# Moving the first down-projection load of each expert behind the next expert's gate/up loads

## Chip, cores and metric

The kernel runs on one core of one Trainium2 chip. The metric is the device time of one execution in microseconds (us), median of several runs.

## What is computed

A trunk of two layers. Each layer mixes tokens (attention, a gated delta net and an HGRN2 scan) and then runs an expert-choice feed-forward network: each of 16 experts picks its best tokens (64 of the 512 latent tokens, and in layer 0 also 32 of the 256 context tokens), and runs them through three weight matrices in float32. The change concerns this last part only:

```python
N_EXPERTS = 16
D_EXPERT = 1408
...
    aff = jax.nn.softmax(jnp.einsum('btd,de->bte', h, router).astype(jnp.float32), axis=-1)
    top_w, top_i = lax.top_k(jnp.swapaxes(aff, 1, 2), cap)
    bidx = jnp.arange(b)[:, None, None]
    xe = h[bidx, top_i]
    a = jnp.einsum('becd,edf->becf', xe, w_gate)
    u = jnp.einsum('becd,edf->becf', xe, w_up)
    y = jnp.einsum('becf,efd->becd', jax.nn.silu(a) * u, w_down) * top_w[..., None].astype(h.dtype)
    return jnp.zeros_like(h).at[bidx, top_i].add(y)
```

With a model width of 1024, the gate, up and down matrices of one expert have 1408 x 1024 numbers each, 17.3 MB together. They are used once.

## The kernel before

Each engine has its own instruction list, written by hand, and they meet through semaphores. In the expert stage:

- SyncE (SP) issues all weight loads, in one queue (`sp_experts`). Gate and up weights come as 8 "pairs" k=0..7 of an expert, each two copies of 704 KB (k=0..3 from the gate matrix, 4..7 from the up matrix). There are four buffers; pair k goes to `gu[k % 4]`. So a load of pair k waits (L1680) until PE has used the pair that lay there, four pairs back. The down weights lie in one buffer `down` with 11 row blocks, loaded by three copies `downs(e, n)`: blocks 0-3 and 4-7 (2 MB each) and 8-10 (1.5 MB). Each waits (L1693) until PE has used these blocks of the previous expert.
- ScalarE (ACT) rounds each weight tile to a "high" part (`high`, L1947) in a ring of four buffers. VectorE (DVE) subtracts it from the tile and gives the "low" part (`low`, L2096). A step p stands for one tile: p=0..5 are pairs k=2..7 of this expert, p=6 and 7 are k=0 and 1 of the next one, p=8..15 are eight groups of down blocks (`DOWN_GROUPS`: 0-1, 2-3, 4-5, then single blocks).
- TensorE (PE) multiplies by both parts and counts each finished step in the semaphore `used`. Its order in `expert` is: k=2 to k=7, next k=0, `turn_h` (it transposes the product of gate and up; L1893 in layer 0, L1873 in layer 1), next k=1, and the eight down groups. So two pairs of the next expert are used before the downs of this one.
- VectorE's order is fixed in `dve_experts`, and it carries out one instruction after the other. In layer 0: low parts of steps 2 to 8, then the product silu(gate)*up (L2146) that `turn_h` waits for, then the low part of step 9, and so on. In layer 1: low parts 2 to 8, the copy of the middle part of "up" (L2130) that `turn_h` waits for from its fifth block on, the low part 9, and the product (L2135). The low part of step 8, the first down group, stands in both ahead of what `turn_h` needs. It needs the high part of step 8, and that the copy `downs(e, 0)`.
- ScalarE makes the high parts 6, 7, 8 and, in layer 0, 9 before it serves `turn_h`'s results.
- GpSimd (POOL) gathers the tokens of later experts and adds the results to the output by indirect DMA, once each per expert.

The loop of `sp_experts` runs over experts 1 to 14; expert 0 and the end are written out.

Of the kernel before, what the change touches and what calls it, by code (L numbers as in the profile page):

```python
# [29 lines left out]
NE, FF = 16, 1408  # L30
# [24 lines left out]
PAIRS = 8  # L55
# [4 lines left out]
def out_tiles(layer):  # L60

    return range(NT_CTX if layer == DEPTH - 1 else 0, NT)
# [78 lines left out]
def trunk_program(nc, t):  # L141

    ctx = ExitStack()
    with ctx:
# [354 lines left out]
        def sync_program(sp):  # L499
            for layer in range(DEPTH):  # L500

                for g, (src, n) in enumerate(loads(layer)):
                    k = layer * LOADS + g
                    if k >= WRING:
                        sp.wait_ge(wfree.sem, k - WRING + 1)
                    if g == N_MOD + len(GROUPS):

                        sp.wait_ge(houtv.sem, houtv.n(layer, 2 * len(out_tiles(layer))))
                    if layer and g == 0:

                        sp.wait_ge(used.sem, used.n(layer - 1, USES * NE))
                    if g == 2:
                        for r in range(2):
                            sp.dma_start(modrow[r:r + 1, :], t["b_mod"][layer:layer + 1, :]).then_inc(bmod.sem, 16)
                    sp.dma_start(wst[k % WRING][:, :, 0:n], src.rearrange("(f p) n -> p f n", p=P)) \
                        .then_inc(wload[k % WRING].sem, 16)
                sp_experts(sp, layer)
            sp.wait_ge(x_out.sem, x_out.n(DEPTH - 1, 16))
            sp.wait_ge(scat.sem, scat.n(DEPTH - 1, 16 * NE))
# [1154 lines left out]
        def sp_experts(sp, layer):  # L1674
            wg, wu, wd = t["moe_w_gate"], t["moe_w_up"], t["moe_w_down"]

            def gate_up(e, k):
                if not isinstance(e, int) or e > 0:
                    sp.wait_ge(used.sem, e * USES + used.n(layer, k - 3 if k >= 6 else k - 11))
                    sp.sem_inc(gu_free.sem, 1)  # L1680
                elif k >= 4:
                    sp.wait_ge(used.sem, used.n(layer, k - 3))
                for part in range(2):
                    m, row = divmod(2 * k + part, KT)
                    src = (wg, wu)[m][layer, bass.ds(e, 1), row * P:(row + 1) * P, :].rearrange("e p n -> p (e n)")
                    sp.dma_start(gu[k % 4][:, part * FF:(part + 1) * FF], src).then_inc(guld[k % 4].sem, 16)

            def downs(e, n):
                r0, r1 = 4 * n, min(4 * n + 4, FT)
                if not isinstance(e, int) or e > 0:  # L1690
                    last = max(d for d, (a, _) in enumerate(DOWN_GROUPS) if a < r1)
                    sp.wait_ge(used.sem, e * USES + used.n(layer, LEAD + PAIRS + last + 1 - USES))
                    sp.sem_inc(down_free.sem, 1)  # L1693
                src = wd[layer, bass.ds(e, 1), r0 * P:r1 * P, :].rearrange("e (r p) n -> p (e r) n", p=P)
                sp.dma_start(down[:, r0:r1, :], src).then_inc(dld[n].sem, 16)


            sp.wait_ge(wov.sem, wov.n(layer, 2 * len(out_tiles(layer))))
            for k in range(4):
                gate_up(0, k)  # L1700

            sp.wait_ge(logit.sem, logit.n(layer, 1))
            for n in range(3):
                downs(0, n)
            for k in range(4, PAIRS):
                gate_up(0, k)
            for k in range(6):
                gate_up(1, k)
            with sp.Fori(1, NE - 1) as e:
                downs(e, 0)  # L1710
                gate_up(e, 6)
                gate_up(e, 7)
                gate_up(e + 1, 0)
                gate_up(e + 1, 1)
                downs(e, 1)
                downs(e, 2)
                for k in range(2, 6):
                    gate_up(e + 1, k)
            downs(NE - 1, 0)
            gate_up(NE - 1, 6)  # L1720
            gate_up(NE - 1, 7)
            downs(NE - 1, 1)
            downs(NE - 1, 2)

        def expert_shape(layer):

# [510 lines left out]
```

## Time and profile before

| | |
|---|---|
| median of 3 runs | 3978.73 us (3953.91 to 3982.98) |
| profiled execution | 3982.98 us |
| its span, first to last instruction | 3981.2 us |
| PE busy, share of the span | 82% |
| DVE busy | 58% |
| ACT busy | 44% |
| mean granted TensorE clock | 0.862 |
| HBM read | 656.44 MB |

The expert stage of layer 0 lies between about 1150 and 2050 us of the span, that of layer 1 between about 3100 and 3981 us. Engine shares are means over the whole span, and PE's busy time is partly modelled. A timeline row has the start in us, the duration in us (of a run of merged instructions, from the first to the last), the engine and line, what it writes and reads, how many, and in brackets how long the engine stood idle before it and what ended that. "DMA to landing" is the time from the issue of a copy to the arrival of all its data.

### The profile page before, as it was taken

The page shows a single profiled execution, that of the slowest core. Times are in us where ns is not written, and L with a number is a line of the kernel's source. Part 1 is how long each engine was busy: PE and PEld are TensorE (multiplying, and loading weights), DVE is VectorE, ACT ScalarE, POOL GpSimd, SP SyncE. Part 2 cuts the span into 40 slices and gives each one's busy share as a digit, 9 for nine tenths or more (in the row PEclk, how much of TensorE's full clock was granted, in tenths as well). Part 3 has the DMA queues.
Part 4 walks back from the last instruction along what each step waited for, and adds up shares of the span by engine and source line. Part 5 has one row for each costly group of instructions (what it writes and reads, how often), then busy time and mean ns, then how long its engine had stood idle before and what let it go on. Part 6 is the DMA issues. An engine that isn't in the chain of part 4 may idle for free.

```text
span 3981.2 us, 59293 instructions
## 1 busy us (share of the span) xinstructions
PE 3252.4 (82%) x24115; PEld 2354.0 (59%) x24115; DVE 2300.3 (58%) x2989; ACT 1743.7 (44%) x2289; POOL 359.8 (9%) x100
## 2 busy tenths in 40 slices
PE   6899977757849888988888999787667688888887
PEld 1465766756436666666642566677553566666665
DVE  0150565586256767677741043656773677877777
ACT  1112531232146667666740114322232576777676
POOL 0000000000011111111100000000000212222112
PEclk9999976856979999999999999788568788888888
DMA  7210000001357888889865110000014589888886
GB/s 253 99 59 21 1 2 2 3 2 44 123 200 290 307 332 316 305 315 340 315 246 201 43 53 1 1 3 3 2 44 158 203 329 356 320 332 314 319 330 248
DMA packets 180705, 680.24 MB, mean 171 GB/s; under 512 B 15436, under 2 KB 25760, under 8 KB 180384
## 3 DMA queue, kind: packets, MB, share of 16 engines
q1 hardware_dynamic: 166088, 637.81, 42.3%
q0 software_dynamic: 6144, 20.98, 2.3%
q10 hardware_dynamic: 8283, 18.67, 1.2%
q8 instruction: 151, 2.47, 0.3%
q14 instruction: 39, 0.31, 0.0%
HBM read 656.44 MB, written 20.97 MB: 170 GB/s over the span
## 4 chain that ended last, share of the span: by engine, by line
PE 60%; DVE 16%; DMA 9%; issue 7%; ACT 6%; ACTq 1%; SPq 0%; DVEq 0%; POOL 0%; PEldq 0%
PE ps L718 13%; PE ps L1835 11%; PE ps L1865 10%; DMA gu<-in_moe_w_gate 6%; PE ps L1290 5%; PE ps L1635 4%; ACT hi L1947 3%; DVE gu_lo L2096 3%; PE ps L657 3%; PE ps L973 2%; DMA arena<-in_w_mod 2%; PE ps L1873 1%; DVE down_lo L2096 1%; PE ps L951 1%; PE ps L964 1%
## 5 line engine op out<-in xcount | busy, mean ns | idle before, releaser
L2096 DVE TENSOR_TENSOR gu_lo<-gu,hi 128x2816 fp32r<-128x2816 f32 x256 | 782.0, 3086 | 346.3 <-ACT hi L1947 322.5
L1947 ACT ACTIVATE hi<-gu 128x2816 fp32r<-128x2816 f32 x256 | 643.4, 2550 | 210.3 <-DMA gu<-in_moe_w_up 148.4
L1835 PE MATMUL ps<-hi,xsplit 128*96 128x512 f32 (+3 forms) x2304 | 606.7, 412 | 75.0 <-ACT hi L1947 57.4
L1835 PEld LDWEIGHTS ps<-hi,xsplit 128*96 128x96 f32 (+1 forms) x2304 | 429.4, 192 | 198.9 <-ACT hi L1947 66.3
L718 PE MATMUL ps<-arena 128*128 128x512 f32 (+2 forms) x1536 | 503.4, 488 | 7.1 <-PE ps L718 4.3
L2096 DVE TENSOR_TENSOR down_lo<-down,hi 128x1024 fp32r<-128x1024 f32 (+1 forms) x256 | 410.6, 1621 | 130.6 <-ACT hi L1947 130.4
L1835 PE MATMUL ps<-gu_lo,xsplit 128*96 128x512 f32 (+3 forms) x1536 | 403.8, 401 | 45.3 <-DVE gu_lo L2096 45.3
L1947 ACT ACTIVATE hi<-down 128x1024 fp32r<-128x1024 f32 (+1 forms) x256 | 347.7, 1375 | 171.5 <-PE ps L1865 119.8
L718 PEld LDWEIGHTS ps<-arena 128*128 128x128 f32 x1536 | 289.7, 190 | 212.3 <-issue 187.0
L1835 PEld LDWEIGHTS ps<-gu_lo,xsplit 128*96 128x96 f32 (+1 forms) x1536 | 283.1, 190 | 138.9 <-DVE gu_lo L2096 74.4
L2176 POOL DMA_INDIRECT arena<-xn_rows,row_of x32 | 53.2, 1662 | 2152.4 <-DVE row_of L2087 2147.7
L625 ACT ACTIVATE arena<-ps 128x256 f32<-128x256 f32 (+3 forms) x132 | 49.5, 403 | 434.8 <-PE ps L718 434.8
L1290 PE MATMUL ps<-arena 64*64 64x64 f32 (+1 forms) x6080 | 208.8, 225 | 31.2 <-DVE arena L1071 21.6
L1290 PEld LDWEIGHTS ps<-arena 64*64 64x64 f32 x6080 | 198.6, 137 | 39.4 <-DVE arena L1071 24.4
L657 PE MATMUL ps<-arena,condT 128*2 128x512 f32 x384 | 173.6, 606 | 48.5 <-DMA arena<-in_w_mod 24.6
L2198 POOL DMA_INDIRECT out<-arena,row_of x16 | 150.7, 9416 | 656.3 <-DVE arena L2110 656.3
L1565 PE MATMUL ps<-arena 64*64 64x64 f32 x2688 | 130.7, 315 | 85.5 <-DVE arena L1446 85.5
L1565 PEld LDWEIGHTS ps<-arena 64*64 64x64 f32 x2688 | 122.6, 219 | 93.5 <-issue 55.8
L1873 PE MATMUL ps<-const,arena 128*128 128x64 f32 x704 | 120.4, 344 | 58.6 <-ACT arena L1975 39.5
L2198 POOL DMA_INDIRECT x_rows<-arena,row_of x16 | 105.5, 6596 | 669.1 <-DVE arena L2116 669.1
L1873 PEld LDWEIGHTS ps<-const,arena 128*128 128x128 f32 x704 | 115.8, 256 | 67.7 <-issue 43.3
L657 PEld LDWEIGHTS ps<-arena,condT 128*2 128x2 f32 x384 | 31.3, 86 | 189.6 <-issue 124.7
(290 smaller groups left out, 4396.6 us busy)
## 6 DMA issues: line engine op xcount, KB each, us to landing
gu<-in_moe_w_gate SPq DMA_DIRECT2D x256, 704.0 KB, 13.6
gu<-in_moe_w_up SPq DMA_DIRECT2D x256, 704.0 KB, 5.9
down<-in_moe_w_down SPq DMA_DIRECT2D x64, 2048.0 KB, 12.6
arena<-in_w_mod SPq DMA_DIRECT2D x24, 2048.0 KB, 8.0
down<-in_moe_w_down SPq DMA_DIRECT2D x32, 1536.0 KB, 17.7
arena<-in_w_in SPq DMA_DIRECT2D x6, 2048.0 KB, 7.9
arena<-in_w_out SPq DMA_DIRECT2D x4, 2048.0 KB, 10.3
arena<-in_w_in SPq DMA_DIRECT2D x4, 1536.0 KB, 6.7
```

What stands on the lines that cost most here:

```text
L657: ins = nc.tensor.matmul(ps[0:2, g % 2, :], lhsT=cT[:, f, :], rhs=w[:, f, :], start=(f == 0), stop=(f == KT - 1))
L718: ins = nc.tensor.matmul(out, lhsT=lhs, rhs=rhs, start=(f == 0), stop=(f == KT - 1))
L973: ins = nc.tensor.matmul(ps[:, unit_bank(n, kv), 0:HD], lhsT=probT[kv][:, kt * P:(kt + 1) * P], rhs=vtok[:, kt, kv * HD:(kv + 1) * HD], st ...
L1290: ins = nc.tensor.matmul(ps[HB[par], bank, c0 + width * h:c0 + width * (h + 1)], lhsT=lhs[HB[par], i, h, :], rhs=rhs(par, h), start=True, ...
L1565: ins = nc.tensor.matmul(ps[HB[c % 2], 2 * (n % 3) + hb, c // 2 * HD:c // 2 * HD + HD], lhsT=a, rhs=b, start=True, stop=True)
L1635: ins = nc.tensor.matmul(ps[:, u % 6, :], lhsT=yT[:, f, i * P:(i + 1) * P], rhs=w[:, f, :], start=(f == 0), stop=(f == KT - 1))
L1835: ins = nc.tensor.matmul(ps[0:lhs.shape[1], 3 * m + b, 0:n], lhsT=lhs, rhs=w[:, c0 + 512 * b:c0 + 512 * b + n], start=(row == 0 and stage ...
L1865: ins = nc.tensor.matmul(ps[0:lhs.shape[1], y_bank + half, :], lhsT=lhs, rhs=w[:, c0:c0 + 512], start=(ft == 0 and stage == 0 and n == 0), ...
L1873: nc.tensor.matmul(ps[:, 6 + ft // 8, (ft % 8) * CAP_L:(ft % 8 + 1) * CAP_L], lhsT=source[:, ft * P:(ft + 1) * P], rhs=cst("ident64"), sta ...
L1947: nc.scalar.activation(hi_part(p, is_last), whole(p), ACT.Copy).then_inc(hi_a.sem, 1)
L2096: nc.vector.tensor_tensor(lo_part(p), whole(p), hi_part(p, is_last).bitcast(F32), ALU.subtract) \
L2198: nc.gpsimd.indirect_dma_start(out=table, out_offset=bass.IndirectOffsetOnAxis(ap=row_of[0:rows_e, e:e + 1].bitcast(U32), axis=0), in_=ye[ ...
```

## The change

Only the order in which SyncE issues the loads of an expert changes. Before, for expert e in the loop: down copy 0; pairs 6 and 7 of e; pairs 0 and 1 of e+1; down copies 1 and 2; pairs 2 to 5 of e+1. After: pairs 2 to 7 of e; pairs 0 and 1 of e+1; down copies 0, 1 and 2. The sequence of gate/up pairs is the same in both, and so is the place of down copies 1 and 2 within it; down copy 0 goes from behind pair 5 of its expert to behind pair 1 of the next expert, in front of down copy 1. The copies, their sizes, their waits and the other engines' lists stay. In the last expert, down copy 0 moves from ahead of pairs 6 and 7 to behind them.

```diff
             for k in range(4, PAIRS):
                 gate_up(0, k)
-            for k in range(6):
-                gate_up(1, k)
+            gate_up(1, 0)
+            gate_up(1, 1)
             with sp.Fori(1, NE - 1) as e:
-                downs(e, 0)
-                gate_up(e, 6)
-                gate_up(e, 7)
+                for k in range(2, PAIRS):
+                    gate_up(e, k)
                 gate_up(e + 1, 0)
                 gate_up(e + 1, 1)
-                downs(e, 1)
-                downs(e, 2)
-                for k in range(2, 6):
-                    gate_up(e + 1, k)
-            downs(NE - 1, 0)
-            gate_up(NE - 1, 6)
-            gate_up(NE - 1, 7)
-            downs(NE - 1, 1)
-            downs(NE - 1, 2)
+                for n in range(3):
+                    downs(e, n)
+            for k in range(2, PAIRS):
+                gate_up(NE - 1, k)
+            for n in range(3):
+                downs(NE - 1, n)
```

## Rows read from the trace of the kernel before

**Rows 1.** The page: busy us, share of the span and instructions of each engine.

```profile
PE 3252.4 (82%) x24115; PEld 2354.0 (59%) x24115; DVE 2300.3 (58%) x2989; ACT 1743.7 (44%) x2289; POOL 359.8 (9%) x100
```

**Rows 2.** Windows: 13 experts of each layer; stretch, length, busy, clock, DMA share, GB/s.

```profile
1225.00:1970.00 745.00, 656.66 (x2981) 478.89 (x2980) 539.13 (x313) 514.58 (x526) 126.69 (x39) 0.95 0.85 316
3187.00:3893.00 706.00, 581.67 (x2496) 479.11 (x2496) 544.68 (x325) 507.98 (x481) 158.66 (x40) 0.85 0.87 329
```

**Rows 3.** Timeline of SyncE's queue in one expert of layer 0.

```profile
1571.87 1.09 SPq L1695 DMA_DIRECT2D down<-in_moe_w_down  x2
...
1599.65 0.38 SPq L1695 DMA_DIRECT2D down<-in_moe_w_down  x1
```

**Rows 4.** Chain of waits in the same expert: start us, us, what.

```profile
1571.16 7.63 DMA gu<-in_moe_w_gate
...
1578.90 2.57 ACT hi L1947
...
1584.50 2.29 DVE down_lo L2096
```

**Rows 5.** Short windows of the same expert and one of layer 1, columns as rows 2.

```profile
1582.00:1587.00 5.00, 1.18 (x6) 0.62 (x4) 5.00 (x3) 3.06 (x2) 0.00 (x0) 1.00 1.03 410
...
1607.00:1612.00 5.00, 5.00 (x25) 3.61 (x24) 4.42 (x2) 4.97 (x5) 0.00 (x0) 1.00 0.05 20
...
3367.00:3369.00 2.00, 2.00 (x11) 2.00 (x11) 1.94 (x2) 0.03 (x1) 0.00 (x0) 0.50 1.00 408
```

**Rows 6.** Down copies issued at 1571.87, 1572.6 and 1599.65: time to landing.

```profile
DMA to landing us min/median/max: 13.8/13.8/13.8
...
DMA to landing us min/median/max: 17.0/17.0/17.0
...
DMA to landing us min/median/max: 8.8/8.8/8.8
```

**Rows 7.** First and last steady expert (28): issue, landing of copy 1, first low part.

```profile
1225.53 1.09 SPq L1695 DMA_DIRECT2D down<-in_moe_w_down  x2
...
DMA to landing us min/median/max: 16.2/16.2/16.2
...
1241.29 2.29 DVE L2096 TENSOR_TENSOR down_lo<-down,hi 128x2048 fp32r<-128x2048 f32 x1
...
3893.11 1.09 SPq L1695 DMA_DIRECT2D down<-in_moe_w_down  x2
...
DMA to landing us min/median/max: 13.4/13.4/13.4
...
3906.44 2.29 DVE L2096 TENSOR_TENSOR down_lo<-down,hi 128x2048 fp32r<-128x2048 f32 x1
```

**Rows 8.** Timeline of ACT, same expert: second 2 MB copy's first group, next expert's k=2.

```profile
1589.80 1.91 ACT L1947 ACTIVATE hi<-down 128x2048 fp32r<-128x2048 f32 x1
...
1604.99 2.56 ACT L1947 ACTIVATE hi<-gu 128x2816 fp32r<-128x2816 f32 x1 [0.32 <-PE ps L1865]
```

**Rows 9.** Timeline of PE: turns after waits, the downs' start, both layers.

```profile
1587.43 2.02 PE L1893 MATMUL ps<-const,arena 96*128 96x96 f32 x11 [4.25 <-DVE arena L2146]
...
1645.53 2.02 PE L1893 MATMUL ps<-const,arena 96*128 96x96 f32 x11 [6.72 <-DVE arena L2146]
...
3366.20 3.25 PE L1873 MATMUL ps<-const,arena 128*128 128x64 f32 x14 [2.54 <-DVE arena L2130]
...
3373.28 1.09 PE L1865 MATMUL ps<-hi,hsplit 128*128 128x512 f32 x4
...
3636.94 1.77 PE L1873 MATMUL ps<-const,arena 128*128 128x64 f32 x14 [2.51 <-DVE arena L2130]
...
3802.89 1.77 PE L1873 MATMUL ps<-const,arena 128*128 128x64 f32 x14 [1.41 <-DVE arena L2130]
...
3807.16 1.17 PE L1865 MATMUL ps<-hi,hsplit 128*128 128x512 f32 x4
```

## The prediction

> **What bounds the kernel now.** I read the page first: PE is busy for 82% of the span [rows 1], but that is a mean over unlike stages. The change touches only SyncE's list of weight loads, so I went to the two expert stages with the table of windows. Between the first and the last of the steady experts, layer 0 takes 745 us for 13 and layer 1 takes 706 us for 13, so 57.3 and 54.3 us each, with the DMA engines busy 0.85 and 0.87 of the time [rows 2]. An expert is 17.3 MB of weights. At the 410 GB/s that the DMA engines reach when they do nothing else [rows 5], that is 42 us of 54 to 57. So neither PE nor DMA is full, and the question is which chain closes the loop from one expert to the next.
>
> SyncE's timeline of one expert of layer 0 shows when the loads go out [rows 3]. From here on "D" is the moment at which the first of the pair of down copies (rows 4 to 7 and rows 8 to 10 of `w_down`) is issued, 1571.87 us here, and k is the number of a gate/up pair. Just ahead of D, SyncE issued k=0 and k=1 of the next expert, as soon as PE had used k=4 and k=5. The first down copy of an expert goes out much later in the list, at 1599.65, when PE is in the previous expert's downs, and lands 8.8 us after, at 1608.5 [rows 6]. Then the DMA engines are nearly idle (20 GB/s between 1607 and 1612) until PE frees a gate/up buffer [rows 5]. The old order uses that hole for the first down copy.
>
> The chain of waits shows what closes the loop [rows 4, 9]: PE uses k=5, SyncE issues next expert's k=1, its copy takes 7.63 us, ACT makes its high part (2.57 us, from 1578.90), VectorE works off the two low parts queued before, then makes the low part of the first down group (1584.50, 2.29 us), and only then, being in order, does the gate*up product (L2146) for which PE waits (turn at 1587.43). From there PE runs through k=1, the downs and k=2 to k=5 almost without a gap, and the loop is closed. In layer 1 VectorE has the same order: low part of the first down group, then the copy of the up half (L2130), for which the later blocks of the turn wait.
>
> **The change, part by part.** Removed: the early issue of `downs(e, 0)` between the loads k=5 and k=6, and with it its wait on the previous expert's second down group. Added: the same 2 MB copy in front of the other two down copies, behind k=0 and k=1 of the next expert. Unmoved: each gate/up load keeps its wait and its place among the gate/up loads, so k=6, 7, 0, 1 go out at the same point of PE's work as before. `downs(e, 0)` finds its wait long fulfilled. SyncE's one more issue of about 0.6 us sits ahead of the next gate/up issue, which waits for PE's use of k=6 anyway.
>
> What this does to data. All 2 MB copies have the same shape, and the copy that used to stand right behind k=1 was `downs(e, 1)`. Now `downs(e, 0)` stands there, so it should land when `downs(e, 1)` landed: 13.8 us after D in this expert, 1585.7 [rows 6]. The queue works in order: the next copy, 1.5 MB, issued 0.7 us later, landed 17.0 us after its issue, so 3.9 us behind it, which is 1.5 MB at 410 GB/s. Everything behind it comes one 2 MB copy later, 2.1 MB / 410 GB/s = 5.1 us.
>
> The new path: down copy lands, ACT 1.9 us (a 128x2048 high part takes 1.91 [rows 8]), VectorE's low part can start. So the new start is D + landing + 1.9, and the loss is that minus the old start. In the example: 13.8 + 1.9 - 12.63 = 3.1 us. The first and last of the 28 steady experts [rows 7] give 16.2 + 1.9 - 15.76 = 2.3 and 13.4 + 1.9 - 13.33 = 2.0. Over the 14 of layer 0 the mean landing is 14.81 and the mean old start 14.48: 2.23 us each, 31.2 us. Over the 14 of layer 1, 14.59 and 14.31: 2.18 each, 30.6 us. None is below 1.2 or above 3.4. The last expert of each layer has no next expert's loads in front, but its down copy is late in the same way: landings 14.1 and 12.4 after D against old starts 12.25 and 12.63, so 3.75 and 1.7, together 5.4 us. Expert 0 keeps its order. Sum 31.2 + 30.6 + 5.4 = 67 us. Bounds from both sides: if the copy lands as early as bandwidth allows, 5.1 us behind k=1's landing (1578.79), the low part starts 7.0 us after that landing instead of 5.7, 1.3 us each and 36 us in all; if all were as the worst, 3.4 each, 98 us. I take 67, by the landings themselves, which contain the gather's traffic.
>
> Does this delay add fully? PE waits 4.2 to 6.7 us for this product in each expert of layer 0 (4.25 and 6.72 in two of them), and 0 to 2.5 us in layer 1 [rows 9]. Nothing else waits there, and everything after follows PE. I take the whole.
>
> Is something else late next? The second down copy lands 5.1 us after the first. ACT wanted its first group at 1589.80, 5.3 us after the low part's start [rows 8]; shifted by the same loss, it has 5.3 + 1.9 - 5.1 = 2.1 us to spare. The third copy comes 3.8 us behind and its first group is wanted only after three more groups of the second copy. The next expert's k=2, another 3.5 us behind, is wanted at 1604.99, with 20.5 + 1.9 - 12.4 = 10 us to spare. The last, k=5, then ends where the first down copy ends now, 1608.5, and is wanted near 1614. So these cost nothing; the cover gone, each costs its lateness once per expert.
>
> **The clock.** PE's stall lowers its granted clock: right after a wait of 2.54 us it stood at 0.50, the lower of its two levels (1.2 instead of 2.4 GHz) [rows 5, 9]. In layer 1 a turn after a 2.54 us wait reached the downs 7.1 us later (3366.20 to 3373.28), one after a 1.41 us wait 4.3 us later [rows 9]. The 14 experts there have a mean of 5.0; the four with waits of 2.5 us have 5.8, 5.8, 7.1 and 7.3, mean 6.5. With 2.2 us more nearly all waits are of that length: +1.5 each, 21 us. In layer 0 all waits are long already; the four shortest go with 6.9 us, the four longest with 7.2, so about 0.4 more each, 5 us. Bounds: nothing, or all of turn, k=1 and its low part at half speed (9.4 instead of 7.0 in layer 0, 8.6 instead of 5.0 in layer 1), 84 us. I take 26.
>
> The Trainium skill's page "TensorE: Matmul & The Clock Gate", section "HAM oscillation — how this bites in real kernels", says that a PE that idles for loads in every tile comes back at half clock every time and pays it over again. That speaks against this change, and by it alone layer 1 would go to the 84 us bound rather than to 26. This trace agrees in part: the turn's 14 matmuls take 3.25 us after a wait of 2.54 and 1.77 after one of 1.41, but 1.77 also after one of 2.51 [rows 9].
>
> **Sum.** 67 + 26 = 93 us. The profiled execution took 3982.98 us around a span of 3981.2, and goes to 4076. The median of the runs is 4.3 us below it, so the forecast is 3978.7 + 93 = 4072, 2.3% slower.
>
> **Rivals.**
> (a) Smaller loss: the down copy follows k=1 by bandwidth alone and the clock costs half of what I take: 36 + 13 = 49 us, 4028. For it: the clock's cost is a scatter of few rows. Against: the landings in [rows 6, 7] are of the same copy in the same place.
> (b) Larger loss: half speed after each stall: 67 + 84 = 151, 4130. For it: 7.3 us occurs. Against: most waits in layer 0 above 5 us still end at 6.3 to 7.4.
> (c) Faster: if the early down copy were still in the queue when k=6 goes out, then dropping it would let k=6, 7, 0 and 1 land up to 5.1 us sooner, more than the 2.2 lost: 28 x 2.9 = 81 us gained, 3898. It decides from the point where the copies of one expert still run at the next one's first gate/up issue. Against: that copy lands at 1608.5 and k=6 goes out at 1613, with 20 GB/s between [rows 5, 6]; in layer 1 the latest landing I found was still ahead of it.
> (d) No change: the copies in flight share the engines, so that a down copy behind k=1 costs the turn nothing: 3979. Against: the 3.9 us between two landings.
>
> **Chances.** Forecast 0.73, (a) 0.12, (b) 0.07, (c) 0.03, (d) 0.05. Range: the forecast with its loss 10% off either way is 4062 to 4082; taking in most of (a) and part of the way to (b) gives 4030 to 4115. One per cent, 40 us, is about what a measurement of this kernel can tell from no change. (a) and (b) both lie beyond it (4018.5), (a) barely: slower 0.91, same 0.06, faster 0.03.
>
> **What would show it.** In SyncE's timeline three down copies follow k=1 at once and none goes out at PE's downs. The first lands 13.4 to 16.2 us after issue. ACT's first 128x2048 high part now waits for DMA on `in_moe_w_down`, about 2.5 us in each expert, a wait absent before. PE's wait on L2146 grows from 5.5 to about 7.7 us. The experts take 59.9 and 58 us. The DMA hole moves to before PE's k=2 and grows. Wrong would be: a landing below 12 us, PE's wait unchanged, or waits of the second and third down groups for DMA.

## The result, and the profile after

| | before | after |
|---|---|---|
| median | 3971.82 us (4 runs, 3953.91 to 3982.98) | 4072.80 us (4 runs, 4070.34 to 4076.30) |
| profiled execution | 3982.98 us | 4068.23 us |
| its span | 3981.2 us | 4066.4 us |
| mean granted clock | 0.862 | 0.853 |

The changed kernel takes 1.026 times as long as the one before (95% interval 1.0217 to 1.0302), slower by 2.6%. The forecast was 4072 us. The kernel before was executed a fourth time beside it, so its median here is 3971.82 and not 3978.73. Its profiled execution is the slowest of the four, 11 us above their median, and that of the changed kernel lies 4.6 us below its own; this is why the two profiled spans differ by 85 us and the medians by 101. Spread over 28 experts, 11 us are 0.4 us each, and run 7 shows 0.6 us between two executions of the same instruction lists of layer 1; differences of that size per expert cannot be told from scatter.

The windows of the changed kernel over the same 13 experts of each layer as in [rows 2], from the first issue of the down copies to the fourteenth (length, busy, clock, DMA share, GB/s; then in layer 1):

```profile
1221.00:1996.00 775.00, 658.58 (x2978) 479.45 (x2977) 540.04 (x312) 513.59 (x519) 126.77 (x39) 0.93 0.81 303
3220.00:3975.00 755.00, 614.03 (x2496) 500.81 (x2496) 548.77 (x326) 508.51 (x482) 159.18 (x40) 0.82 0.81 307
```

Layer 0 has 59.6 us per expert instead of 57.3, layer 1 has 58.1 instead of 54.3. The numbers of recorded instructions are the same to within a few, and in layer 0 so are the busy times. In layer 1, PE's busy time rose by 32 us, from 582 to 614, for the same 2496 recorded matmuls, at a granted clock of 0.82 instead of 0.85. The DMA engines' busy time stayed (0.85 of 745 us and 0.81 of 775 are both about 630), so their share fell only because the stretch became longer.

The timeline of SyncE's queue in one expert of layer 0, the one that answers to [rows 3]; D, the issue of the first copy of `w_down` behind k=1, is now 1579.13:

```profile
1574.14 4.75 SPq L1686 DMA_DIRECT2D gu<-in_moe_w_gate  x4
1579.13 4.22 SPq L1695 DMA_DIRECT2D down<-in_moe_w_down  x3
1584.05 8.19 SPq L1686 DMA_DIRECT2D gu<-in_moe_w_gate  x4
1592.57 35.98 SPq L1686 DMA_DIRECT2D gu<-in_moe_w_up  x8
```

Three down copies go out together, and none between k=5 and k=6, which the last row merges. The landing of the first of them, and then the chain of waits of the same expert:

```profile
DMA to landing us min/median/max: 13.9/13.9/13.9
```

```profile
1579.13 13.87 DMA down<-in_moe_w_down
1593.01 0.02 issue
...
1593.11 1.92 ACT hi L1943
...
1595.44 1.81 issue
1597.26 0.69 DVE arena L2142
...
1597.99 2.02 PE ps L1889 x11
```

This is the chain of [rows 4] with another link: it ran through the gate copy of k=1, and now runs through the down copy. The "issue" of 1.81 us is the rest of VectorE's low part of step 8, which began at 1595.05. (All lines behind `sp_experts` are 4 lower: L1943 is `high`, L2092 `low`, L2142 the product, L2126 the copy of up, L1889 and L1869 the turn.)

Who waited for whom in those 13 experts of layer 0, in us, times, longest:

```profile
DVE down_lo L2092 <- ACT hi L1943: 115.1, 78, 3.4
...
PE ps L1889 <- DVE arena L2142: 102.7, 13, 8.4
...
ACT hi L1943 <- DMA down<-in_moe_w_down: 46.5, 13, 4.6
```

and in layer 1:

```profile
ACT hi L1943 <- DMA down<-in_moe_w_down: 62.8, 13, 5.1
...
PE ps L1869 <- ACT arena L1983: 22.1, 13, 2.1
```

ScalarE waits for the down copy in every expert, 3.6 and 4.8 us, where in the same 13 experts of the kernel before it never did. PE's wait for the product is 7.9 us per expert; it was 5.5. In layer 1, PE also waits 1.7 us for ScalarE's own copies of up (L1983), which stand behind the late high part. The DMA engines' hole, as in [rows 5], still ends where k=6 goes out, and is now longer:

```profile
1614.00:1619.00 5.00, 5.00 (x23) 3.52 (x22) 3.07 (x3) 4.35 (x4) 0.00 (x0) 1.00 0.12 50
1619.00:1624.00 5.00, 5.00 (x24) 3.71 (x23) 5.00 (x2) 4.97 (x4) 0.00 (x0) 1.00 0.00 0
```

Means over the 14 steady experts of each layer, with times from D. In layer 1 the last part of the turn is its last 14 matmuls, and the last row is the mean of the 13 intervals between the 14 values of D:

| | layer 0 before | after | layer 1 before | after |
|---|---|---|---|---|
| landing of the copy behind k=1 | 14.81 | 14.65 | 14.59 | 13.87 |
| start of low part 8 | 14.48 | 16.69 | 14.31 | 15.91 |
| last part of the turn to first down matmul | 6.99 | 7.04 | 5.02 | 7.23 |
| granted clock in the 5 us ahead of that matmul | 0.72 | 0.72 | 0.87 | 0.52 |
| per expert | 57.27 | 59.63 | 54.31 | 58.05 |

Low part 8 is 2.21 us later in layer 0 and 1.60 in layer 1; the stretch from turn to downs is 0.05 and 2.21 longer. The sums, 2.26 and 3.81, are the growth of an expert, 2.36 and 3.74, to within 0.1 us.

What that looks like at PE in layer 1, to be held against the turns in [rows 9]:

```profile
3527.38 1.10 PE L1869 MATMUL ps<-const,arena 128*128 128x64 f32 x8 [1.68 <-ACT arena L1983]
3529.82 2.89 PE L1869 MATMUL ps<-const,arena 128*128 128x64 f32 x14 [1.34 <-DVE arena L2126]
3532.48 2.69 PE L1831 MATMUL ps<-hi,xsplit 128*128 128x512 f32 x6
3534.97 2.40 PE L1831 MATMUL ps<-gu_lo,xsplit 128*128 128x512 f32 x6
3537.21 1.09 PE L1861 MATMUL ps<-hi,hsplit 128*128 128x512 f32 x4
```

From the last part of the turn to the downs it is 7.4 us, in a turn whose last 14 matmuls and both parts of k=1 run slow. Before, nine of the 14 experts had 4.3 us there. Windows of the same stretch of the changed kernel show the clock (columns as [rows 2]): it stands at 0.50, the lower of its two levels, while k=1 is worked off, and is back when the downs begin:

```profile
3532.00:3534.00 2.00, 2.00 (x8) 1.81 (x8) 1.66 (x4) 1.40 (x3) 0.00 (x0) 0.50 1.03 419
3537.00:3539.00 2.00, 2.00 (x10) 1.69 (x9) 1.14 (x2) 1.06 (x1) 0.00 (x0) 0.98 1.01 414
```

### The profile page after: what moved, and what is told of

Same layout as the page of the kernel before. It is cut to its first block, busy times and chain, and to the rows that moved or that the text cites. A ratio compares the mean times of both kernels' runs of the same rounds, so it can differ in the third digit from the quotient of the medians.

```text
span 4066.4 us, 59265 instructions
## 1 busy us (share of the span) xinstructions
PE 3289.5 (81%) x24115; PEld 2378.9 (59%) x24115; DVE 2306.4 (57%) x2989; ACT 1745.6 (43%) x2289; POOL 359.9 (9%) x100
## 4 chain that ended last, share of the span: by engine, by line
PE 59%; DVE 16%; DMA 13%; issue 6%; ACT 5%; ACTq 1%; SPq 1%; DVEq 0%; POOL 0%; PEldq 0%
PE ps L718 12%; PE ps L1831 11%; DMA down<-in_moe_w_down 10%; PE ps L1861 10%; PE ps L1290 5%; PE ps L1635 3%; DVE gu_lo L2092 3%; ACT hi L1943 3%; PE ps L657 3%; DMA arena<-in_w_mod 2%; PE ps L973 2%; PE ps L951 1%; PE ps L964 1%; PE ps L1869 1%; DVE arena L1446 1%
## 5 line engine op out<-in xcount | busy, mean ns | idle before, releaser
L2092 DVE TENSOR_TENSOR gu_lo<-gu,hi 128x2816 fp32r<-128x2816 f32 x256 | 781.0, 3086 | 317.3 <-ACT hi L1943 317.1
L1943 ACT ACTIVATE hi<-gu 128x2816 fp32r<-128x2816 f32 x256 | 642.9, 2551 | 178.6 <-DMA gu<-in_moe_w_up 145.1
L1831 PE MATMUL ps<-hi,xsplit 128*96 128x512 f32 (+3 forms) x2304 | 623.9, 421 | 71.1 <-ACT hi L1943 55.4
L1831 PEld LDWEIGHTS ps<-hi,xsplit 128*96 128x96 f32 (+1 forms) x2304 | 440.1, 197 | 201.3 <-ACT hi L1943 69.6
L2092 DVE TENSOR_TENSOR down_lo<-down,hi 128x1024 fp32r<-128x1024 f32 (+1 forms) x256 | 413.7, 1623 | 242.8 <-ACT hi L1943 242.7
L1943 ACT ACTIVATE hi<-down 128x1024 fp32r<-128x1024 f32 (+1 forms) x256 | 348.8, 1376 | 321.9 <-PE ps L1861 128.3
L1831 PE MATMUL ps<-gu_lo,xsplit 128*96 128x512 f32 (+3 forms) x1536 | 419.1, 413 | 38.8 <-DVE gu_lo L2092 38.8
L1831 PEld LDWEIGHTS ps<-gu_lo,xsplit 128*96 128x96 f32 (+1 forms) x1536 | 294.9, 198 | 136.2 <-DVE gu_lo L2092 69.3
L1869 PE MATMUL ps<-const,arena 128*128 128x64 f32 x704 | 122.5, 346 | 82.2 <-ACT arena L1971 39.6
L1869 PEld LDWEIGHTS ps<-const,arena 128*128 128x128 f32 x704 | 115.2, 255 | 95.4 <-issue 45.0
L1635 PE MATMUL ps<-arena 128*128 128x512 f32 x320 | 142.3, 607 | 0.5 <-PE ps L1635 0.3
## 6 DMA issues: line engine op xcount, KB each, us to landing
down<-in_moe_w_down SPq DMA_DIRECT2D x64, 2048.0 KB, 15.5
```

Of the source, the lines that this page charges most:

```text
L1635: ins = nc.tensor.matmul(ps[:, u % 6, :], lhsT=yT[:, f, i * P:(i + 1) * P], rhs=w[:, f, :], start=(f == 0), stop=(f == KT - 1))
L1831: ins = nc.tensor.matmul(ps[0:lhs.shape[1], 3 * m + b, 0:n], lhsT=lhs, rhs=w[:, c0 + 512 * b:c0 + 512 * b + n], start=(row == 0 and stage ...
L1869: nc.tensor.matmul(ps[:, 6 + ft // 8, (ft % 8) * CAP_L:(ft % 8 + 1) * CAP_L], lhsT=source[:, ft * P:(ft + 1) * P], rhs=cst("ident64"), sta ...
L1943: nc.scalar.activation(hi_part(p, is_last), whole(p), ACT.Copy).then_inc(hi_a.sem, 1)
L2092: nc.vector.tensor_tensor(lo_part(p), whole(p), hi_part(p, is_last).bitcast(F32), ALU.subtract) \
```

## The experiments

The theory (A): the first down copy is late by being behind k=1, and this reaches PE because VectorE, an in-order engine, has the low part of step 8 ahead of what the turn needs; PE's longer stall then costs clock. The rivals: (B) bytes moved behind k=1, or loads moved later, cost time by themselves; (C) the clock has no part.

**1. The changed load order, the turn served first.** VectorE's product (layer 0), its copy of up and ScalarE's copies of up (layer 1) go ahead of step 8:

```diff
-                for p in steps(2, 9, is_last):
+                for p in steps(2, 8, is_last):
                     low(e, p, is_last)
...
                                                 ALU.mult).then_inc(h_v.sem, 1)
+                    low(e, 8, is_last)
                     low(e, 9, is_last)
```

(and the same in layer 1 behind `up_c`, for `low` and for `high`)

> The changed load order, with VectorE serving the turn first: in layer 0 the product silu(gate)*up, in layer 1 the copy of the middle part of up, now stand ahead of the low part of step 8 (the first down group) and not behind it; in layer 1 ScalarE's two copies of up also stand ahead of its high part of step 8. Theory A (the late down copy costs time only because what the turn needs stands behind step 8 in two in-order engines): the product can start where VectorE is through with low part 7, about D+14.5 instead of D+18.9; the downs then start at about D+22 instead of D+26.7 in layer 0 (4.8 us less, 14 times, 67 us) and at about D+22.6 instead of D+26.2 in layer 1 (3.5 us, 14 times, 50 us): about 3955 us, 3930 to 3990. Rival B (the loss comes from the loads themselves: more bytes behind k=1, later k=2 to 5, whatever VectorE's order): stays within 15 us of the changed kernel's 4072.

Measured: 3990.81 us, 1.0062 of the kernel before (1.0039 to 1.0086). Of the 101 us lost, 82 are back, with every load where the change has it. That takes (B) out as the main cause. Layer 0 took 55.4 us per expert (59.6), layer 1 56.2 (58.1), so the second layer gave back 1.8 us instead of the 3.5 expected, and the total stops just above the top of my range. There PE's wait moved from the turn to the first down matmul, which needs the product and its split; these stand on VectorE behind low parts 8 and 9, and so still behind the late copy. In 13 experts of layer 1:

```profile
PE ps L1861 <- DVE hsplit L2138: 35.1, 13, 4.5
```

The changed kernel had no such wait. VectorE's timeline in one expert of layer 0 shows the product (L2144) at once behind low part 7, and the wait for the high part of step 8 behind it:

```profile
1449.79 6.09 DVE L2093 TENSOR_TENSOR gu_lo<-gu,hi 128x2816 fp32r<-128x2816 f32 x2 [0.69 <-ACT hi L1943]
1455.80 1.74 DVE L2144 TENSOR_TENSOR arena<-arena,ps 96x512 f32<-96x512 f32 x3
1458.83 4.49 DVE L2093 TENSOR_TENSOR down_lo<-down,hi 128x2048 fp32r<-128x2048 f32 x2 [1.29 <-ACT hi L1943]
```

**2. The same reordering on the kernel before.**

> The kernel before (early first down copy) with the same two reorderings in VectorE and ScalarE. Theory A: in layer 0 the turn starts 2.3 us sooner, as low part 8 no longer stands before the product, 35 us in all; in layer 1 the downs wait for the split of the hidden state, whose instructions keep their total, so 0 to 1 us each, 10 us: about 3927 us against 3972, 3905 to 3955. Rival B: no change, 3972, as the order of ready work on VectorE would not matter.

Measured: 3962.55 us, 0.9984 (0.9968 to 1.0000). A gain of 7 us, and I had forecast 45. The windows over 13 experts of each layer:

```profile
1221.00:1923.00 702.00, 648.83 (x2978) 469.44 (x2977) 537.31 (x312) 512.23 (x524) 126.80 (x39) 0.97 0.89 335
3143.00:3865.00 722.00, 589.45 (x2496) 483.10 (x2496) 545.33 (x326) 507.29 (x481) 158.61 (x40) 0.84 0.85 321
```

Layer 0 gained 3.3 us per expert (54.0), more than forecast. Layer 1 lost 1.2 (55.6). There ScalarE's copies of up wait for PE to finish k=7, and with the high part of step 8 now behind them it began at D+13.8 instead of D+11.2; PE then stood 25.1 us in 13 experts ahead of the first down matmul:

```profile
PE ps L1865 <- DVE hsplit L2142: 25.1, 13, 2.1
```

The forecast had costed the move on VectorE and not on ScalarE. The windows add up to a gain of 28 us over 28 experts, more than the 7 of the medians; 16 of the 21 us between them is that the profiled execution of the kernel before lies 13 us above the median that this run was held against, and this run's own 3 below. Since runs 1 and 2 differ in the load order alone, the late copy still costs 1.4 us per expert in layer 0 (55.4 against 54.0) and 0.7 in layer 1 with the turn served first, instead of 2.4 and 3.7: 28 us in the medians instead of 101.

**3. Later by one more copy.** The same bytes stand behind k=1, in another order:

```diff
-                for n in range(3):
+                for n in (1, 0, 2):
                     downs(e, n)
```

> The changed kernel with the three down copies in the order 1, 0, 2: the first down group's copy now lands one 2 MB copy (5.1 us at 410 GB/s) later again; the same bytes stand behind k=1 in total. Theory A: low part 8 starts 5.1 us later in each of 30 experts, 153 us, and some more for the clock, 20 us: about 4245 us, 4215 to 4275. Rival B (the bytes behind k=1, not which of them come first): no change from 4072. Rival C (only part of the lateness reaches PE since another chain runs nearly as late): well below 4200.

Measured: 4228.28 us, 1.0659 (1.0624 to 1.0695). 155 us above the changed kernel, for a copy that lands 5.1 and 5.3 us later in the steady experts of the two layers. Low part 8 starts at D+21.74 in layer 0 and D+21.17 in layer 1, 5.05 and 5.26 us later than in the changed kernel, and the experts grow by 5.28 and 5.11 us. So each us of lateness is a us per expert: nothing else runs nearly as late. The extra 20 us for the clock that I had added did not come: turn to downs is 7.12 and 7.23 us, as in the changed kernel. ScalarE in one expert:

```profile
1363.10 2.56 ACT L1943 ACTIVATE hi<-gu 128x2816 fp32r<-128x2816 f32 x1 [2.33 <-DMA gu<-in_moe_w_gate]
1373.66 3.71 ACT L1943 ACTIVATE hi<-down 128x2048 fp32r<-128x2048 f32 x2 [8.00 <-DMA down<-in_moe_w_down]
```

**4. PE kept busy in its stall.** On the changed kernel:

```diff
+            def keep_warm(n):
+                for _ in range(n):
+                    nc.tensor.matmul(ps[:, 7, :], lhsT=ident, rhs=const[:, 0:512], start=True, stop=True)
...
+                if not folded(layer):
+                    keep_warm(7)
                 if folded(layer):
                     pe.wait_ge(sil_a.sem, e * 2 + sil_a.n(layer, 2))
+                    keep_warm(2)
                     for ft in range(FT):
+                        if ft == 4:
+                            keep_warm(1)
```

> The changed kernel, with matmuls on constants put into PE's stall at the turn (7 of 128x512 in front of it in layer 0; 2 in front and 1 before its fifth block in layer 1), into a bank that is overwritten later; nothing of the result comes from them. If PE's idle time lowers its clock and this is part of the loss: the time from turn to downs falls from 7.0 to about 5.4 in layer 0 and from 7.3 to about 4.3 in layer 1, 22 + 42 = 64 us: about 4008 us, 3990 to 4040. If the clock is no part: 4072, or a little more.

Measured: 4016.62 us, 1.0128 (1.0094 to 1.0162), 56 us less for matmuls that compute nothing. The stall itself stayed: low part 8 and the turn came within 0.4 us of where they had. Layer 0 went from 59.6 to 58.3 us per expert, layer 1 from 58.1 to 55.5. PE's timeline in layer 1, where L1875 are the added matmuls:

```profile
3609.62 1.88 PE L1875 MATMUL ps<-const 128*128 128x512 f32 x4
3611.34 1.10 PE L1869 MATMUL ps<-const,arena 128*128 128x64 f32 x8
3612.27 1.08 PE L1875 MATMUL ps<-const 128*128 128x512 f32 x2
3613.77 1.77 PE L1869 MATMUL ps<-const,arena 128*128 128x64 f32 x14 [0.42 <-DVE arena L2135]
3615.36 1.53 PE L1831 MATMUL ps<-hi,xsplit 128*128 128x512 f32 x6
3616.72 1.43 PE L1831 MATMUL ps<-gu_lo,xsplit 128*128 128x512 f32 x6
```

The turn's 14 take 1.77 us and k=1's parts 1.53 and 1.43, against 2.89, 2.69 and 2.40 above. The window of this stretch, and then those over 13 experts of each layer:

```profile
3614.00:3616.00 2.00, 2.00 (x17) 1.91 (x17) 2.00 (x2) 0.00 (x0) 0.00 (x0) 1.00 1.04 417
1224.00:1981.00 757.00, 719.02 (x3155) 497.31 (x3154) 539.51 (x312) 512.15 (x519) 126.36 (x39) 0.99 0.82 310
3206.00:3926.00 720.00, 607.23 (x2574) 478.41 (x2574) 543.48 (x325) 506.12 (x479) 157.89 (x40) 0.87 0.85 322
```

The mean granted clock is 0.99 and 0.87, where the changed kernel had 0.93 and 0.82. In layer 0 too the changed kernel had the lower of the two levels (0.50, 1.2 of 2.4 GHz) right after a stall of 8.1 us, between 1720 and 1722 us:

```profile
1720.00:1722.00 2.00, 2.00 (x7) 1.41 (x6) 2.00 (x3) 2.00 (x3) 0.00 (x0) 0.50 1.03 421
```

(C) falls. The 56 us are not all the change's: in layer 0 the changed kernel's 7.04 us from turn to downs were 6.99 before, so the 1.3 us gained there were lost in the kernel before as well. In layer 1, turn to downs went from 7.23 to 4.27 us; the kernel before had 5.02, so 2.2 of these 3.0 us are the change's.

**5. The copy cut in two.** On the kernel before: blocks 0 and 1, all that step 8 needs, stay early; blocks 2 and 3 go behind k=1 with a semaphore of their own:

```diff
             with sp.Fori(1, NE - 1) as e:
-                downs(e, 0)
+                downs(e, 0, 0)
                 gate_up(e, 6)
                 gate_up(e, 7)
                 gate_up(e + 1, 0)
                 gate_up(e + 1, 1)
+                downs(e, 0, 1)
                 downs(e, 1)
```

> The kernel before with down copy 0 cut in two: row blocks 0 and 1 (1 MB, all that step 8 needs) stay early, where the kernel before has the whole copy; blocks 2 and 3 (1 MB, step 9) go behind k=1 of the next expert, with a semaphore of their own. Theory A (the loss is the lateness of step 8): 1 MB behind k=1 lands some 2.5 us after it, before step 9 is wanted, so there is no loss: within 12 us of the kernel before, 3960 to 3982. Rival B (bytes moved behind k=1 are what costs): half of the loss, 4020.

Measured: 3965.12 us, 0.9989 (0.9973 to 1.0004). Half the bytes moved as in the change, at no cost, and neither layer became longer (56.7 and 53.4 us per expert):

```profile
1219.00:1956.00 737.00, 657.28 (x2978) 480.03 (x2977) 538.98 (x312) 513.73 (x525) 126.74 (x39) 0.94 0.85 319
3175.00:3869.00 694.00, 576.52 (x2496) 474.39 (x2496) 543.60 (x326) 507.15 (x481) 158.32 (x40) 0.85 0.88 333
```

What costs is that step 8's own rows are late, not that more bytes stand behind k=1.

**6. One place earlier.** On the changed kernel, in the loop:

```diff
                 gate_up(e + 1, 0)
+                downs(e, 0)
                 gate_up(e + 1, 1)
-                for n in range(3):
+                for n in range(1, 3):
                     downs(e, n)
```

> The changed kernel with down copy 0 one place earlier, between k=0 and k=1 of the next expert (in the last expert unchanged). Theory A: now k=1 lands 5.1 us later, and low part 7 and with it step 8 and the turn: measured against the kernel before, step 8 starts 5.1 us later and not 2.2 (layer 0) or 1.6 (layer 1), so about 3 us x 28 = 84 us above the changed kernel: 4155 us, 4120 to 4190. Rival B (only the total behind the gate/up loads counts, or an earlier place helps step 8): 4072 or below.

Measured: 4174.12 us, 1.0507 (1.0477 to 1.0538). Issued earlier, and 101 us slower than the changed kernel: now k=1 is late. The window rows

```profile
1224.00:2045.00 821.00, 656.85 (x2977) 478.72 (x2976) 539.03 (x312) 512.03 (x519) 126.80 (x39) 0.90 0.77 286
3274.00:4077.00 803.00, 618.68 (x2496) 508.87 (x2496) 547.23 (x326) 508.73 (x481) 158.55 (x40) 0.80 0.76 288
```

give 63.2 and 61.8 us per expert, 5.9 and 7.5 above the kernel before, where the copy's own time is 5.1. Of layer 1's 7.5 us, 2.2 are again the stretch from turn to downs (7.18 us, where the kernel before had 5.02). In the stretch from k=4's use to the turn, k=1 and then step 8 close the loop; a copy placed there costs its whole transfer. Placed behind k=1, it has the 5.7 us that k=1's high and low parts take after landing ([rows 4]: 1578.79 to 1584.50), less its own 1.9 us, to hide in.

**7. A version that beats both.** The early down copy, and VectorE's product first in layer 0 alone:

```diff
-                for p in steps(2, 9, is_last):
+                for p in steps(2, 9 if folded(layer) else 8, is_last):
                     low(e, p, is_last)
...
                                                 ALU.mult).then_inc(h_v.sem, 1)
+                    low(e, 8, is_last)
                     low(e, 9, is_last)
```

> The kernel before (early first down copy) with VectorE's product ahead of its low part of step 8 in layer 0 alone; layer 1 as before. The run with both layers reordered had 54.0 us per expert in layer 0 against 57.3, and 55.6 in layer 1 against 54.3. Theory A: the layer 0 part gains alone: 3.3 x 14 = 46 us, so about 3923 us, 3910 to 3940. If the two layers' results do not add: 3955 to 3970.

Measured: 3932.14 us, 0.9902 (0.9872 to 0.9931). 1% faster than the kernel before and 141 us faster than the changed one. The windows give 54.3 and 53.7 us per expert, against 57.3 and 54.3. The edit leaves layer 1's lists as they were, so the 0.6 us there are scatter between two executions; the 3.0 us of layer 0, 42 us over its 14 experts, agree with the gain of the medians (41):

```profile
1220.00:1925.00 705.00, 649.96 (x2977) 470.12 (x2976) 537.40 (x312) 512.05 (x520) 126.79 (x39) 0.97 0.89 333
3144.00:3841.00 697.00, 577.87 (x2496) 475.56 (x2496) 544.00 (x326) 507.51 (x481) 158.26 (x40) 0.85 0.88 332
```

**8. The same with PE kept busy:** 2 matmuls on constants ahead of the turn in layer 0, in layer 1 3 ahead of k=2 and 2 ahead of the transposes of the gate half.

> The previous kernel with matmuls on constants in PE's stalls, into a bank that is overwritten later: 2 ahead of the turn in layer 0; in layer 1, 3 ahead of k=2 and 2 ahead of the transposes of the gate half. Theory: they keep the clock up; in layer 0 turn to downs falls from 6.7 to about 5.2 us (20 us in all), in layer 1 k=2 and k=5 run at 1.44 instead of up to 2.7 us per six matmuls where VectorE does not hold them (up to 2 us each, 15 us in all): 35 us less than the previous kernel, about 3890 us. Rival: they only lengthen PE's queue, no gain or a small loss.

Measured: 3939.78 us, 0.9926 (0.9900 to 0.9951): no gain over run 7. The clock did rise, as the rows show beside those of run 7:

```profile
1221.00:1917.00 696.00, 660.08 (x3027) 469.20 (x3026) 537.54 (x312) 511.52 (x520) 126.80 (x39) 0.99 0.90 338
3143.00:3848.00 705.00, 604.85 (x2625) 469.29 (x2624) 546.87 (x325) 507.16 (x480) 174.40 (x40) 0.92 0.86 328
```

In layer 1 the clock went from 0.85 to 0.92 and the 13 experts from 697 to 705 us. Layer 0 gained 9 us. PE's waits for VectorE's copy of up, in those 13 experts of run 8 and then of run 7, show what became of the faster matmuls:

```profile
PE ps L1873 <- DVE arena L2140: 36.3, 13, 2.9
```

```profile
PE ps L1873 <- DVE arena L2130: 11.3, 7, 2.5
```

PE reached the turn sooner and stood there 2.8 us in every expert, and from the last part of the turn to the downs it then took 6.99 us on average instead of 5.00. The clock gained in one place was lost in the next. Faster matmuls where PE then waits for another engine give nothing.

## Why the prediction was right, and where it was not

- *The copy behind k=1 lands when the one there landed before.* Right in layer 0 (14.65 against 14.81). In layer 1 it landed 0.7 us sooner than that, 13.87 against 14.59; the step took the old landings as they stood. Why it is sooner is not shown.
- *New start of low part 8 = D + landing + 1.9.* D + landing + 2.04 in both layers.
- *The loss per expert.* 2.23 forecast and 2.21 measured in layer 0; 2.18 and 1.60 in layer 1. The term was mis-sized there by the 0.7 us of the landing. Over 28 experts it is 53 us and not 62. How firm this is stays open: run 7, whose lists in layer 1 are those of the kernel before, started low part 8 at D+13.65 and not at D+14.31, and held against that the delay would be 2.26 us.
- *It adds in full.* Shown by run 3: 5.05 and 5.26 us later, 5.28 and 5.11 us per expert.
- *Nothing else is late next.* In neither layer did step 10 or a later one wait for a down copy; the wait on `in_moe_w_down` occurs once per expert. But the list left out ScalarE's copies of up in layer 1, behind the late high part in its own queue; PE waits 1.7 us there. In time that wait lies before VectorE's and is covered by it, so the sum of the delays did not suffer. But it is idle time of PE that came on top: the stop ahead of the last 14 matmuls stayed at 1.3 us on average.
- *ScalarE's wait for the down copy, 2.5 us.* It was 3.6 and 4.8. The other signs came nearly as said: PE's wait for the product was 7.9 us where 7.7 had been forecast, the experts took 59.6 and 58.1 where it was 59.9 and 58, and only the last steady expert's landings, 13.3 and 12.9 us, lay below the range.
- *The clock, 21 us in layer 1 and 5 in layer 0.* The largest miss: 2.21 us per expert in layer 1, 31 us, and 0.05 in layer 0, 1 us. For layer 1 I had taken the mean of the four longest waits. After the change all but the last turn of layer 1 were like the two worst, 7.2 to 7.4 us. Their stops ahead of the last 14 matmuls were 1.3 us, shorter than the 2.5 of the old worst, so the length of that one wait, by which the term was worked out, is not what sets the cost. Whether the second stop, for ScalarE, does is not shown. In layer 0 the stall was already long enough that a longer one cost no more; run 3 says the same, with a wait of 13 us and 7.12 us from turn to downs. The Trainium skill's page "TensorE: Matmul & The Clock Gate", section "HAM oscillation — how this bites in real kernels", says that a PE which idles for loads in each tile comes back at half clock each time. Layer 1's trace agrees, with VectorE and ScalarE as what PE idles for: 0.52 in the 5 us ahead of the downs. Its 7.2 us on average stay below the 8.6 of my bound, in which the whole stretch runs at half speed.
- *The last experts, 5.4 us.* Layer 0's turn came at D+19.5 instead of 15.2, 4.3 us. Layer 1's at D+15.5 instead of 15.1.
- *The sum.* By the terms, delay, clock and last experts come to 53, 32 and 5 us: 90, against a forecast of 93. Taken directly, from D of the first steady expert to the first down matmul of the last one, layer 0 grew by 35 us and layer 1 by 51, and the two profiled spans differ by 85. The total is closer than the terms deserve, and that is luck: the layer 1 delay was 8 us too large and its clock term 10 us too small, and layer 0's clock term 4 us too large. That the medians differ by 101 and not by 85 is the place of the two profiled executions in their scatter, as said above; against the median that the prediction started from, 3978.7, it is 94. One bound of the delay was also added up wrongly: 3.4 us in each of 28 experts is 95, not 98. Nothing hangs on it.
- *The rivals.* (a) and (b) differ from the forecast in sizes alone: the copy landed by the old landings, not sooner by bandwidth as (a) has it, in layer 0 at least, and of (b)'s longer stretch at half speed layer 1 showed 2.2 us of 3.6 and layer 0 nothing on top of what it had. (c) and (d) needed a copy in flight when k=6 goes out, or shared engines. The hole in the windows excludes the first; runs 3 and 5, that the place in the queue decides by the whole copy's time, exclude the second.

## What to carry to other kernels

A load that is issued early into an idle stretch of the queue looks out of order, and sorting the list by order of use moves it into the busiest stretch. Before doing so, find the link that closes the loop and ask what the new load will stand ahead of in every in-order engine: here its high part held ScalarE and its low part held VectorE, while what PE wanted was ready. Serving first what the bottleneck waits for took back 82 of the 101 us. On top of the better order it gave 1%, but only when it was confined to the layer where the other in-order engine did not pay for it.

## What the runs showed that I had not expected

The third down copy in a row can hold SyncE up. Two copies together took 1.09 us to issue; three took 4.19 us on average in layer 0 and 2.16 in layer 1, with 1.2 to 4.3 us for the third alone in layer 0 and 0.4 to 2.0 in layer 1. SyncE's issues of down copies, over layer 0 of the changed kernel (min/median/max in ns):

```profile
L1695 SPq DMA_DIRECT2D down<-in_moe_w_down x45: 378/383/4316, 1220.6 to 2046.2; - x45
```

and over that of the kernel before:

```profile
L1695 SPq DMA_DIRECT2D down<-in_moe_w_down x44: 378/384/587, 1225.5 to 2019.4; - x44
```

The median is the same, the longest 4.3 us against 0.6. It cost nothing here that the trace shows: ScalarE's waits for gate and up loads in 13 experts of layer 0 add up to 70.5 us, and were 71.8 before. In a queue with less slack it could delay the next load. What holds the third copy is not shown.
